# Both orders of the next power in one PSUM bank, evicted by ScalarE, in the delta heads' inversion

**Profiler page.** How to read it: one execution, slowest core, us unless ns; L and a number is a source line. 1 busy time by engine, 2 the same in 40 slices (tenths; PEclk the granted TensorE clock), 3 DMA queues, 4 the chain that set the end, 5 groups by cost and what they waited for, 6 DMA issues and landing times.

```text
span 2891.0 us, 40046 instructions; the slowest of 8 cores (2879.9 to 2891.5 us)
## 1 busy us (share of the span) xinstructions
PE 2297.2 (79%) x12610; PEld 1246.7 (43%) x12610; DVE 1295.5 (45%) x3438; ACT 894.4 (31%) x2113; POOL 474.5 (16%) x784
## 2 busy tenths in 40 slices
PE   2167777777777777788988648699999776999996
PEld 0153454545454545455533213244444332444442
DVE  3003666666666666666677872422100334221003
ACT  1023545454545454545344421311100023111000
POOL 1101322222222222222100001011111110111110
PEclk8558767676767676769788759799999987999998
DMA  8922344444243434343532208399898984998885
GB/s 197 172 34 42 65 70 60 68 57 70 57 70 58 69 59 69 61 68 63 89 59 56 48 15 175 66 153 153 147 150 150 177 170 75 152 149 151 151 150 126
DMA packets 126823, 287.07 MB, mean 99 GB/s; under 512 B 11520, under 2 KB 59904, under 8 KB 126624
## 3 DMA queue, kind: packets, MB, share of 16 engines
q0 software_dynamic: 63504, 230.91, 48.7%
q1 hardware_dynamic: 63120, 53.61, 7.7%
HBM read 498.43 MB, written 16.92 MB: 178 GB/s over the span
## 4 chain that ended last, share of the span: by engine, by line
PE 64%; DVE 18%; issue 7%; ACT 5%; DMA 5%; DVEq 0%; SPq 0%; POOL 0%; ACTq 0%; POOLq 0%
PE ps_f L1400 34%; PE ps_f L699 9%; PE ps_i L835 5%; PE ps_j L844 3%; DMA wb<-w_ada 3%; PE ps_j L841 2%; DVE chr L1182 2%; DVE chp L1180 2%; DVE oo L1127 2%; DMA x<-xT 2%; PE ps_s L797 1%; DVE sab L1113 1%; PE ps_s L796 1%; PE ps_k L1379 1%; DVE sa L1114 1%
## 5 line engine op out<-in xcount | busy, mean ns | idle before, releaser
L699 PE MATMUL ps_f<-hT,wb 128*128 128x512 bf16 x1792 | 478.3, 407 | 1.7 <-DVE emf L590 1.0
L1400 PE MATMUL ps_f<-h,wb 128*128 128x512 bf16 x2048 | 445.4, 381 | 31.1 <-ACT h L1440 31.1
L1400 PE MATMUL ps_f<-rt,wb 128*128 128x512 bf16 x2048 | 446.9, 379 | 3.4 <-DVE rt L1477 3.4
L1400 PEld LDWEIGHTS ps_f<-h,wb 128*128 128x128 bf16 x2048 | 201.0, 98 | 275.6 <-issue 36.2
L1400 PEld LDWEIGHTS ps_f<-rt,wb 128*128 128x128 bf16 x2048 | 200.3, 98 | 245.5 <-issue 4.3
L1370 POOL DMA_DIRECT2D wb<-w x256 | 135.1, 528 | 849.4 <-PE ps_f L1400 837.6
L898 ACT ACTIVATE chq<-ps_i 128x256 fp32r<-128x256 f32 x320 | 122.2, 382 | 452.7 <-PE ps_i L835 452.7
L1477 DVE TENSOR_TENSOR rt<-rl 128x512 bf16<-128x512 f32 x128 | 88.7, 693 | 361.8 <-ACT rl L1446 361.8
L699 PEld LDWEIGHTS ps_f<-hT,wb 128*128 128x128 bf16 x1792 | 165.5, 104 | 167.7 <-issue 38.3
L835 PE MATMUL ps_i<-chq,chp 128*128 128x128 f32 x512 | 141.4, 368 | 105.8 <-DVE chr L1182 54.7
L1481 DVE COPY ft<-ps_f 128x512 f32<-128x512 f32 x32 | 22.1, 691 | 428.2 <-PE ps_f L1400 428.2
(11 more groups left out here) (282 smaller groups left out, 3612.3 us busy)
## 6 DMA issues: line engine op xcount, KB each, us to landing
wb<-w POOLq DMA_DIRECT2D x256, 512.0 KB, 6.5
wb<-w_ada POOLq DMA_DIRECT2D x96, 512.0 KB, 8.5
wb<-w_in POOLq DMA_DIRECT2D x56, 512.0 KB, 6.2
bc<-scr_fm SPq DMA_DIRECT2D x128, 128.0 KB, 6.8
wb<-w_out POOLq DMA_DIRECT2D x32, 512.0 KB, 7.6
x<-xT SPq DMA_DIRECT2D x4, 2048.0 KB, 37.4
x<-xT SPq DMA_DIRECT2D x2, 4096.0 KB, 29.4
y<-ft SPq DMA_DIRECT2D x32, 256.0 KB, 2.5
```

The costliest lines, as they stand in the source:

```text
L699: ins = e.matmul(PS[bank][:], wb(i)[:, kc, :], hT[:, kc, tk], start=kc == 0, stop=kc == 15)
L1400: ins = e.matmul(PS[BK[j]][:], wb(i)[:, kc, :], rhs, start=kc == 0 and kq == 0, stop=kc == 15 and (kind != 'w2' or kq == 3))
```

**Starting point.**

| What | Value |
|---|---|
| Time, median of three | 2895.11 us (2892.95 to 2896.64) |
| The profiled execution's own time | 2894.28 us |
| Its span on the core shown | 2891.0 us |
| Busy, share of the span | PE 79%, PEld 43%, DVE 45%, ACT 31%, POOL 16% |
| TensorE busy in 300:600, 600:1000, 1000:1300 us (inside the delta heads) | 232.74, 305.71, 232.81 us, of 1000 us together |
| Granted TensorE clock in the same stretches | 0.71, 0.70, 0.72 |
| VectorE and ScalarE busy, the same 1000 us | 662.0 and 476.9 us |
| ScalarE evictions and conv work of the projections, seen in 800:852 us | 0.58 to 1.15 us each |

**Reference program.**

```python
lower = jnp.where(strict, jnp.einsum('bnhik,bnhjk->bnhij', kb, kc) * decay, 0.0)
a_mat = lower + jnp.eye(CHUNK, dtype=lower.dtype)
rhs = jnp.concatenate([vc * bc[..., None], kb * jnp.exp(gc)[..., None]], axis=-1)
sol = lax.linalg.triangular_solve(a_mat, rhs, left_side=True, lower=True, unit_diagonal=True)
u, w = sol[..., :dv], sol[..., dv:]
...
def step(s, xs):
    v_new = u_i - jnp.einsum('bhck,bhkv->bhcv', w_i, s)
    o = jnp.einsum('bhck,bhkv->bhcv', qg_i, s) + jnp.einsum('bhij,bhjv->bhiv', attn_i, v_new)
    s = s * jnp.exp(gl_i)[..., None, None] + jnp.einsum('bhck,bhcv->bhkv', kd_i, v_new)
```

**Patch.** The next power's two orders go to the two halves of bank `ps_i`, and one ScalarE activation evicts all 512 columns into the new tile `cqp` (256 columns in step 5, which needs one order only). Bank `ps_j` keeps the R product alone, and VectorE only adds it. The products of a power wait for `i_ev` alone; the R product waits for `j_ev` of the R before. `j_ev` and `j_mm` count 6 per item instead of 7.

```diff
     MLR = [sbs("mlr%d" % i, [128, 3, 2, 128], F32) for i in range(2)]
-    CHQ = [sbs("chq%d" % i, [128, 2, 128], F32) for i in range(2)]
-    CHP = [sbs("chp%d" % i, [128, 2, 128], F32) for i in range(2)]
+    CQP = [sbs("cqp%d" % i, [128, 2, 2, 128], F32) for i in range(2)]
...
                 if 0 <= n < NA and u == 3:
                     p = n % 2
                     if n >= 2:
-                        e.wait_ge(sem('j_ev'), 7 * (n - 2) + 3)
+                        e.wait_ge(sem('j_ev'), 6 * (n - 2) + 1)
                     e.wait_ge(sem('kq_sb'), n + 1)
...
@@ -823,32 +822,33 @@
                         e.wait_ge(sem('mlr'), m + 1)
                         if m >= 1:
                             e.wait_ge(sem('i_ev'), 6 * m)
-                            e.wait_ge(sem('j_ev'), 7 * m)
-                        P, Q, R = MLR[p][:, 0], MLR[p][:, 1], MLR[p][:, 2]
+                        P, Q = MLR[p][:, 0], MLR[p][:, 1]
                     else:
                         e.wait_ge(sem('i_ev'), 6 * m + k - 1)
-                        e.wait_ge(sem('j_ev'), 7 * m + k - 1)
-                        P, Q = CHP[(k - 1) % 2], CHQ[(k - 1) % 2]
-                        R = MLR[p][:, 2] if k == 2 else CHR[(k - 1) % 2]
+                        P, Q = CQP[(k - 1) % 2][:, 1], CQP[(k - 1) % 2][:, 0]
+                    R = MLR[p][:, 2] if k == 2 else CHR[(k - 1) % 2][:]
                     for d in range(2):
                         if k <= 5:
                             ins = e.matmul(PS['i'][:, d * 128:d * 128 + 128], P[:, d, :].bitcast(F32R), Q[:, d, :].bitcast(F32R),
                                            start=True, stop=True)
+                    for d in range(2):
+                        if k <= 4:
+                            ins = e.matmul(PS['i'][:, 256 + d * 128:384 + d * 128], Q[:, d, :].bitcast(F32R), P[:, d, :].bitcast(F32R),
+                                           start=True, stop=True)
                     if k <= 5:
                         ins.then_inc(sem('i_mm'), 1)
-                    for d in range(2):
-                        if k <= 4:
-                            ins = e.matmul(PS['j'][:, d * 128:d * 128 + 128], Q[:, d, :].bitcast(F32R), P[:, d, :].bitcast(F32R),
+                    if k >= 2:
+                        if k > 2 or m >= 1:
+                            e.wait_ge(sem('j_ev'), 6 * m + k - 2)
+                        for d in range(2):
+                            ins = e.matmul(PS['j'][:, d * 128:d * 128 + 128], Q[:, d, :].bitcast(F32R), R[:, d, :].bitcast(F32R),
                                            start=True, stop=True)
-                        if k >= 2:
-                            ins = e.matmul(PS['j'][:, 256 + d * 128:384 + d * 128], Q[:, d, :].bitcast(F32R), R[:, d, :].bitcast(F32R),
-                                           start=True, stop=True)
-                    ins.then_inc(sem('j_mm'), 1)
+                        ins.then_inc(sem('j_mm'), 1)
...
                     p = m % 2
                     e.wait_ge(sem('kbv'), m + 1)
                     e.wait_ge(sem('i_ev'), 6 * m + 5)
-                    e.wait_ge(sem('j_ev'), 7 * m + 6)
+                    e.wait_ge(sem('j_ev'), 6 * m + 5)
                     for d in range(2):
                         ins = e.matmul(PS['i'][:, d * 128:d * 128 + 128], TTB[:, d, :], VB[p][:, d, :], start=True, stop=True)
                     ins.then_inc(sem('i_mm'), 1)
...
                 m, k = n - 1, u + 1
                 if 0 <= m < NA and k <= 5:
-                    e.activation(CHQ[k % 2][:].bitcast(F32R), PS['i'][:, 0:256].rearrange("p (d n) -> p d n", d=2), AF.Copy
+                    w = 2 if k <= 4 else 1
+                    e.activation(CQP[k % 2][:, 0:w].rearrange("p a d n -> p (a d n)").bitcast(F32R), PS['i'][:, 0:256 * w], AF.Copy
                                  )._wait_ge(sem('i_mm'), 6 * m + k).then_inc(sem('i_ev'), 1)
...
                 m, k = n - 1, u + 1
                 if 0 <= m < NA and k <= 6:
-                    e.wait_ge(sem('j_mm'), 7 * m + k)
-                    ps = PS['j'][:].rearrange("p (a d n) -> p a d n", a=2, d=2)
-                    R = MLR[m % 2][:, 2] if k == 2 else CHR[(k - 1) % 2][:]
-                    if k <= 4:
-                        ins = e.tensor_copy(CHP[k % 2][:].bitcast(F32R), ps[:, 0])
-                    if 2 <= k <= 5:
-                        ins = e.tensor_tensor(CHR[k % 2][:].bitcast(F32R), R, ps[:, 1], ALU.add)
-                    if k == 6:
-                        ins = e.tensor_tensor(TTB[:], R, ps[:, 1], ALU.add)
-                    ins.then_inc(sem('j_ev'), 1)
+                    if k >= 2:
+                        e.wait_ge(sem('j_mm'), 6 * m + k - 1)
+                        ps = PS['j'][:, 0:256].rearrange("p (d n) -> p d n", d=2)
+                        R = MLR[m % 2][:, 2] if k == 2 else CHR[(k - 1) % 2][:]
+                        dst = CHR[k % 2][:].bitcast(F32R) if k <= 5 else TTB[:]
+                        e.tensor_tensor(dst, R, ps, ALU.add).then_inc(sem('j_ev'), 1)
                 if 0 <= m < NA and k == 7:
                     if m >= 2:
                         e.wait_ge(sem('ws0'), 2 * (m - 2) + 2)
                         e.wait_ge(sem('ws1'), 2 * (m - 2) + 2)
                     e.tensor_copy(WT[m % 2][:], PS['j'][:, 0:256].rearrange("p (d n) -> p d n", d=2)
-                                  )._wait_ge(sem('j_mm'), 7 * m + 7).then_inc(sem('j_ev'), 1)
+                                  )._wait_ge(sem('j_mm'), 6 * m + 6).then_inc(sem('j_ev'), 1)
```

More of the change, by code:

```diff
@@ L782, in pe_mix @@
                     if ci == 0:
-                        e.wait_ge(sem('j_ev'), 7 * m + 7)
+                        e.wait_ge(sem('j_ev'), 6 * m + 6)
                     for d in range(2):
```

**Predicted.** TensorE was taken as busiest but unsaturated, waiting in order at each step's first product. 58 us saved behind the R sum, less 6 us and a few more, gave about 50 us net: 2845 us, range 2800 to 2885.

**After the run.** The kernel now needs 2.5% less time.

The changed kernel takes 2821.75 us (median of four, 2820.91 us at the lowest); the kernel before, timed beside it, 2895.62 us. The ratio is 0.9745, 95% interval 0.9726 to 0.9764: faster by 74 us.

What follows compares the result with a forecast made beforehand.

Steps and rivals of the forecast that it cites:

- The 50.4 us behind chr: TensorE's wait for the R sum at a step's first product, 300 to 1300 us; nearly all should go, 58 us over 64 slots.
- what is cut loose matters more: In the inversion steps, the next power no longer waits for the R sum; claimed to matter more than the moved evictions.
- could add to it: A shorter VectorE queue for the scan could add to the net gain of about 50 us; no size given.
- the step that the prediction read: One delta slot's step: VectorE finishes scan work, then copies the power, adds R; the first product starts after 0.72 us waiting.
- The 19.0 us behind chp: First product's wait for VectorE's copied power, 300 to 1300 us; mostly becomes a ScalarE wait, 0.59 us replacing 0.42 us.
- some 6 us and a few more on top: Costs at the first product: 0.2 us in each of 28 chp cases, 6 us, plus a few us more behind ScalarE.
- ScalarE's queue becomes the releaser everywhere: about 2920 us: Slower case: projection evictions in ScalarE's queue add 0.21 us in 256 steps, 54 us, half exposed; slower given 0.11.

Runs made afterwards that it cites:

- two loads that looked alike: Dead 128x256 VectorE work added to the changed kernel: copies in steps 2 to 5, 2876.7 and 2877.3 us; adds ahead of the R sum, 2884.4 us.

**Why the time fell, and where the prediction was right.**

**The main cause.** In the kernel before, the first product of each step of the inversion waited until VectorE had copied one power out of PSUM and then added R: in 1000 us of the delta stage TensorE stood there 50 us behind the R sum and 19 us behind the copy. The change takes the copies off VectorE and stops waiting for the R sum, and those waits are gone. Of the 74 us, putting the copies and the wait for R back together returns 63 us (2884.6 against 2821.2 us). The larger part is the copies leaving VectorE's queue: 52 us by itself, and 29 us where the wait for R has already gone. No longer waiting for R is worth 35 us by itself and 11 us once the copies are gone. The last 11 of the 74 us come with the rest of the change, above all ScalarE evicting both orders, and were not taken apart. In the trace with both put back, the saving that remains lies in slots (one item's turn each) that carry projection matmuls as filler, mostly tiles 0 and 1 of each head: 207.7 us against 227.2 us before in 13 slots of one core, and 207 to 212 against 223 to 235 us over the eight cores. Against it stands tile 3, with 143.3 against 138.4 us in 7 slots.

**Direction and time.** Forecast 2845 us (2800 to 2885) and a gain of 50 us; measured 2821.75 us and 74 us. The direction and the place, the wait of the first product, were right; the size was a third too small.

**"The 50.4 us behind chr" (the R sum) "should nearly all go."** They all went. But the prediction gave this to the uncoupling ("what is cut loose matters more") and left the shorter VectorE queue as something that "could add to it". The runs turn that round: with the coupling kept and only the copies gone, the wait behind R drops from 50 to 20.9 us in the same 1000 us. R was late mostly because a 0.42 us copy, started after all of the step's products, stood in front of it. In the step that the prediction read, VectorE was not held up by the scan: it had been idle for 0.24 us before the copy, waiting for those products. Cutting loose is not worth little, though: from the run with both put back, it alone takes 26 us of TensorE's idle time in the stage, and taking the copies off alone 27 us.

**"The 19.0 us behind chp" (the copied power) "mostly turn into the same wait for ScalarE", with some 6 us and a few more on top.** Right in kind, too small. The wait behind ScalarE rose by 37 us per 1000 us (27 to 64.2 us): 0.594 us instead of 0.381 us, and a start after four products instead of two. So over the whole stage the waits at the first product fell by 37.6 us (102.2 to 64.6 us on one core), not by 50.

**The term that was missing, and the step that failed.** The sum took only waits and held TensorE's own time constant. It was not: in the delta stage on one core, beside the 37.6 us at the first product, the scan's wait for its state fell from 99.6 to 90.0 us (the R product's waits rose by 6 us), and all idle time by 45.7 us. The other 22.9 us of 68.6 us are busy time of the same matmuls at a higher granted clock; 19.7 us of it lie in the 13 slots of tiles 0 and 1 (192.6 to 172.9 us). Of these slots 9 ran below a granted clock of 1.00 (2.4 GHz) before the change, and none after; over the eight cores it was 7 to 11, and none after. Such a dip costs 1.5 to 2.8 us of a slot: tile 0 took 15.8 to 16.0 us at 1.00, 17.5 us at 0.90 and 18.6 to 18.7 us at 0.82. In the slot looked at, the clock fell after 3 us in which TensorE was busy for 1.28 us, with three waits of 0.5 to 0.6 us close together, one of them for the R sum. The Trainium skill (TensorE: Matmul & The Clock Gate, HAM oscillation — how this bites in real kernels) describes a kernel in which the wait for a DMA, several us long and repeated in every round, puts TensorE back to the slow clock each time. These slots agree that repeated waits cost the clock, though no single wait in them was longer than 0.7 us.

So two errors stood against each other: the first product's waits fell by 12 us less than forecast, and 31 us that the sum did not hold came from other waits and from busy time. That the forecast came within 24 us owes something to that.

**"ScalarE's queue becomes the releaser everywhere: about 2920 us"** (the forecast's way to a slower kernel). It became the only releaser of the first product, but its price was exposed in few places: tile 3 of each head, where ScalarE has most to do (12.5 us busy of a slot of 20 us, with single operations of 1.0 to 1.3 us), is the one slot that did not gain (138.4 to 139.7 us over 7 slots), and with the copies and the wait for R put back, the slots of tiles 4 to 6, which carry no such filler, took 362.9 against 362.2 us before, 21 slots together. One merged eviction is also less work than two: 594 ns against twice 381 ns. The Trainium skill (Perfetto Trace Analysis, Optimizing Scalar/DVE Operations) says that each operation of ScalarE or VectorE carries an overhead of its own and that larger ones can pay where the engine is saturated; the 168 ns saved agree on the overhead, although ScalarE was not saturated (526 us busy of 1109).

**What to carry to other kernels.**

When a wait names an engine of moderate load (VectorE was busy 66% of the stage), look at what stands in front of the named instruction in its queue: taking work off that queue paid more here than removing the dependence, and after either one the other was worth much less, so their gains must not be added. Ask of the new owner's queue what it will hold back: here the wait behind ScalarE rose by 37 us in 1000 us. Where TensorE runs at either clock, look at its busy time as well as its waits, and count the slots that lose the full clock. There is no fixed rate between the two: the change took 45.7 us of idle and 22.9 us of busy time, while putting the wait for R back alone added 13.5 us of idle and took 7 us of busy time. And when a load is put back as a test, put it back in its old form and place: two loads that looked alike cost 56 and 63 us where the true one cost 29 us.

**What the runs showed of the hardware that was not expected.**

An add of two SBUF tiles on VectorE, 128x256 in float32, takes 0.42 us alone and was stretched to 0.86 us beside a GpSimd add of 0.73 us; over 300 to 1300 us its mean was 514 ns, ahead of the R sum. The copy of the same size out of PSUM stayed at a mean of 424 ns in the same place. The Trainium skill (SBUF — State Buffer, Who interferes with whom) says that a VectorE instruction with two SBUF inputs contends with a GpSimd one that reads SBUF, and that one with at most one SBUF input does not, outside the two-port modes; this trace agrees with both, by the two means of 514 and 424 ns.

Putting the wait for R back alone made TensorE's idle time in the stage 13.5 us longer (190.3 to 203.8 us on core 0) but its busy time 7 us shorter (849.9 to 842.9 us), with a mean granted clock of 0.74 instead of 0.73: so the busy time does not follow the idle time. That it depends on where the waits fall is a guess that no run here tests.
